# A two-layer streaming encoder on one Trainium2 core: the last residual added by tokens, and the sample's values in four column strips

## The chip, the core and the metric

The kernel runs on one core of a Trainium2 chip. A core has a matrix engine (TensorE, PE in the rows; PEld is its loading of stationary operands), a vector engine (VectorE, DVE), a scalar engine (ScalarE, ACT), GpSimd (POOL) and a queue that issues transfers (SyncE, SP). Each runs its own list of instructions in order and waits for the others through semaphores. SBUF holds tiles of 128 partitions. PE writes to PSUM, which here is eight banks of 512 fp32 columns on 128 partitions. The metric is device time in microseconds for one whole step, and the median of the timed runs is compared.

## What is computed

Two layers, each with a half-step feed-forward block, a mixer and another half-step feed-forward block. 256 prompt tokens and 32 sample tokens go through together, so there are 288 columns of tokens (T). Of the reference, the parts that the change touches:

```python
def half_step_ffn(x, g_pre, g_post, w_up, w_down):
    h = rms_norm(x, g_pre) @ w_up
    gate, up = h[..., :D_FF], h[..., D_FF:]
    y = (jax.nn.silu(gate) * up) @ w_down
    return x + 0.5 * rms_norm(y, g_post)

# in the sparse attention, for 8 heads of width 64
    att = jnp.einsum('thd,tkhd->thk', q, k_sel).astype(jnp.float32) * ATT_SCALE
    p = jax.nn.softmax(att, axis=-1).astype(v.dtype)
    return jnp.einsum('thk,tkhd->thd', p, v_sel)
```

The kernel does the selection of keys as a mask that is added to the logits. The sample's 32 queries see 544 keys (512 cached and 32 new ones).

## The kernel before

Activations stand by channels: `x` is eight chunks of 128 channels (partitions) by 288 tokens, and a weight matrix is the stationary operand. Each weight is split in two parts, `whi` by ScalarE (`split_hi`) and `wlo` by VectorE or GpSimd (`split_lo`), and each product is three matmuls of 288 columns (`triple`, L1395 to L1397). One unit is 128 output columns of a weight. PE goes through the units in order, and the other engines prepare weights some units ahead.

**The end of the program.** The last feed-forward block ends with `down_step(3, 5, 1, ...)`: two passes d = 0 and 1, each of six units (two output columns `col` in three parts of 8, 8 and 6 chunks of the inner dimension), which add up in PSUM banks 0 to 3. ScalarE saves each finished output (`save_y`: its square for the norm, and `y`). `sum_y` then adds the squares over channels for each token (L1414 and L1417, results in banks 5 to 7), `post_root` takes the root (L512), VectorE the reciprocal (L932, tile `rcol`, tokens on partitions). PE turns `rcol` so that it lies along the columns (L1435), with filler matmuls around it (`keep_busy`, L1406). VectorE then makes `upd = y * gain * r` for a chunk (L942) and adds it to `x` (L950), for eight chunks one after the other. PE turns the new `x` to tokens by rows (L1913: half a row of 512 channels for 128, 128 and 32 tokens, then the other half; n = 0 to 5), ScalarE copies each piece out of PSUM to `xrow` (L866), and SP sends it off (L467).

**The sample's attention in a mixer.** `logits(n)` does four heads: each head's queries (64 partitions by 32 columns) are the stationary operand and fill one strip of 32 PSUM partitions (L1757 and L1758). Heads 4n to 4n+3 are taken, so that neighbours lie in different halves of the 64-partition rows. `softmax_max`, `softmax_exp` and `softmax_norm` follow; the last multiplies the 544 probabilities by the reciprocal of their sum (L1207). `turn` transposes them (L1790, L1791). `values(n)` (L1809 and L1812) has the cached values as stationary operand (128 keys by 64 channels) and 32 columns of probabilities as the moving one: head after head fills one half of the partitions of bank 3, in two rounds of two heads. `save_att_sample` (L748) copies bank 3 into the sample's columns of `y`. PE's list around it: `conv(2, 0)`, `values(0)`, `logits_pair(6)`, `conv(2, 1)`, `values(2)`, `turn(4)`, `turn(5)`, `logits_pair(8)`, `conv(3, ..)`, `values(1)`, `turn(6)`, `turn(7)`, `conv_mean()`, `values(4)`, `turn(8)`, `turn(9)`, `values(6)`, `conv_var()`, `values(8)`, and then the output projection. `logits_pair` and `values(2..8)` belong to the prompt's heads, `conv` (L1730) to the convolution.

Of the kernel before, what the change touches and what calls it, by code (L numbers as in the profile page):

```python
# [18 lines left out]
P = 128  # L19
# [27 lines left out]

UP_STEPS = DFF // STRIP
# [42 lines left out]
def build(nc, ins, consts, outs):  # L91
    (y_prompt, y_sample, prompt_k, prompt_v, prompt_ki, prompt_conv,
     sample_k, sample_v, sample_ki, sample_conv) = outs
    with ExitStack() as ctx:
# [88 lines left out]
        probP = sb("probP", [P, 4, 384])  # L183
        assert at[0] <= kc_at
# [21 lines left out]
        wtlo = sb("wtlo", [P, KD, WIDX], F32R)  # L206
        assert at[0] <= proj_at + 24 * T * 4
# [117 lines left out]
        att_saved = sem("att_saved")  # L325
        rows_out = sem("rows_out")
# [3 lines left out]
        yT_done = sem("yT_done")  # L330
        yrow_ready = sem("yrow_ready")
# [15 lines left out]
        def _(sp):  # L347
# [126 lines left out]
        def _(act):  # L474
# [40 lines left out]
            def save_y(s, c, b, slot, unit):  # L515
# [4 lines left out]
                act.activation(y[:, bass.ds(c * T, T)], bank(b), ACT.Copy).then_inc(y_saved, 1)  # L520
# [5 lines left out]
            def ffn(f, s):  # L526
# [49 lines left out]

                def down_step(i, last):
                    for d in range(2):
                        for j in range(6):
                            if j >= 4:  # L580
                                save_y(s, 4 * i + 2 * d + j - 4, 2 * d + j - 4, j - 4, ud + 12 * i + 6 * d + j)
                            ahead(i, 6 * d + j, last)

# [30 lines left out]
            def mixer(m, s):  # L614
# [130 lines left out]

                def save_att_sample():
                    act.wait_ge(pv_done, 10 * m + 4)
                    act.activation(y[:, 4 * T:8 * T].rearrange("p (c t) -> p c t", c=4)[:, :, SEQ:T],  # L748
                                   bank(3, n=P).rearrange("p (c t) -> p c t", c=4), ACT.Copy).then_inc(att_saved, 1)
# [112 lines left out]
            for n in range(6):  # L862
                half, tt = divmod(n, 3)
                act.wait_ge(yT_done, n + 1)
                k = TOK[tt][1]
                act.activation(xrow[0:k, tt, half * 512:(half + 1) * 512], bank(n, slice(0, k), n=512),  # L866
                               ACT.Copy).then_inc(yrow_ready, 1)
# [3 lines left out]
        def _(dve):  # L871
# [55 lines left out]
            def residual(s, g, hq_next, g_next, last=None):  # L927
# [4 lines left out]
                dve.reciprocal(rcol[:], rcol[:]).then_inc(rcol_ready, 1)  # L932
                if last is not None:
# [20 lines left out]
                if hq_next is not None:  # L954
                    add(0)
                    dve.wait_ge(x_ready, 8 * (s + 1) + 1)
                    dve.tensor_scalar(hh[:, 0, :], x[:, 0, :], par[:, g_next:g_next + 1], None,  # L957
                                      ALU.mult).then_inc(hh_ready, 1)
                    gained(1)
                    low_x(hq_next, g_next, 0)  # L960
                    add(1)
                    for c in range(2, KD):
                        gained(c)
                        add(c)
                        low_x(hq_next, g_next, c - 1)
                        if c == 4 and last is not None:
                            split_last(*last, 1)
                    low_x(hq_next, g_next, KD - 1)
                else:
                    for c in range(KD):  # L970
                        if c < KD - 1:
                            gained(c + 1)
                        add(c)
# [62 lines left out]
            def mixer(m, s, g, hq_next, g_next):  # L1036
# [163 lines left out]
                def softmax_norm(n):  # L1200
# [4 lines left out]
                    link(dve.reciprocal(stat[:, c + 6:c + 6 + k], stat[:, c + 4:c + 4 + k]))  # L1205
# [755 lines left out]
```

## Time and profile before

| what | value |
|---|---|
| median of 3 runs | 1227.45 us (1227.16 to 1228.05) |
| profiled execution: its time | 1226.5 us |
| profiled execution: its span on the core | 1224.7 us |
| PE / PEld busy | 1212.2 us (99%) / 1157.7 us (95%) |
| VectorE / ScalarE / GpSimd busy | 799.1 us (65%) / 629.2 us (51%) / 144.4 us (12%) |

The span runs from the first instruction to the last on the core, and the profiled time has 1.8 us around it. Shares are of the span. PE's busy time is modelled and counts overlapping matmuls, so 99% does not say that PE does useful work all the time. Times in the rows below are in microseconds from the span's start.

### The profile page before, as it was taken

How to read it: one execution, taken by the hardware profiler on the slowest of the kernel's cores; microseconds unless marked ns; L12 is line 12 of the kernel's file. 1: busy time of each engine (PE TensorE's matmuls, PEld its weight loads, DVE VectorE, ACT ScalarE, POOL GpSimd, SP SyncE). 2: the span in 40 equal slices, each digit the busy share in tenths (PEclk: the TensorE clock that was granted, in tenths of full speed). 3: DMA queues.
4: the chain of work that ended last, by engine and by line, in shares of the span. 5: the costliest groups of instructions: out<-in, count | busy, mean ns of one | idle time of the engine just before them, and what ended most of it. 6: DMA issues, size and time to landing. Idle time of an engine off the chain costs nothing.

```text
span 1224.7 us, 24595 instructions
## 1 busy us (share of the span) xinstructions
PE 1212.2 (99%) x9497; PEld 1157.7 (95%) x9497; DVE 799.1 (65%) x1470; ACT 629.2 (51%) x1057; POOL 144.4 (12%) x85
## 2 busy tenths in 40 slices
PE   9999999999999999999999999999999999999997
PEld 8999999979869999999999999998896799999997
DVE  6766654779566866654487665448985677666543
ACT  5544444545856644444454444435475765444442
POOL 3000010066610000000000000003564000000000
PEclk9999999999999999999999999999999999999999
DMA  7554555535904355544535455455376044545451
GB/s 218 182 171 164 168 169 163 179 110 153 243 31 134 107 196 171 170 154 164 165 104 198 151 167 182 157 169 182 99 199 181 2 162 157 186 163 167 150 171 41
DMA packets 189270, 189.84 MB, mean 155 GB/s; under 512 B 9530, under 2 KB 185130, under 8 KB 189198
## 3 DMA queue, kind: packets, MB, share of 16 engines
q1 hardware_dynamic: 188366, 188.26, 48.3%
q8 instruction: 51, 0.84, 0.3%
q0 software_dynamic: 672, 0.51, 0.2%
q14 instruction: 21, 0.17, 0.0%
q10 hardware_dynamic: 160, 0.07, 0.0%
HBM read 179.21 MB, written 3.93 MB: 150 GB/s over the span
## 4 chain that ended last, share of the span: by engine, by line
PE 93%; DVE 3%; issue 1%; ACT 1%; DMA 1%; ACTq 0%; DVEq 0%
PE ps L1395 26%; PE ps L1397 26%; PE ps L1396 26%; PE ps L1730 3%; PE ps L1474 1%; PE ps L1475 1%; PE ps L1478 1%; DMA raw<-in_ffn_w_up 1%; DVE upd L942 1%; PE ps L1406 1%; PE ps L1772 1%; DVE x L950 1%; ACT whi L487 1%; PE ps L1794 0%; DVE wlo L883 0%
## 5 line engine op out<-in xcount | busy, mean ns | idle before, releaser
L883 DVE TENSOR_TENSOR wlo<-raw,whi 128x1024 fp32r<-128x1024 f32 (+1 forms) x285 | 341.7, 1200 | 287.5 <-ACT whi L487 282.8
L1395 PE MATMUL ps<-hh,wlo 128*128 128x288 f32 x1768 | 525.9, 297 | 2.1 <-DVE wdiag L1136 1.1
L1396 PE MATMUL ps<-hl,whi 128*128 128x288 f32 x1768 | 521.6, 295 | 0.0
L1397 PE MATMUL ps<-hh,whi 128*128 128x288 f32 x1768 | 519.9, 294 | 0.0
L487 ACT ACTIVATE whi<-raw 128x1024 fp32r<-128x1024 f32 (+1 forms) x329 | 339.8, 1035 | 244.4 <-PE ps L1397 228.4
L1395 PEld LDWEIGHTS ps<-hh,wlo 128*128 128x128 f32 x1768 | 331.3, 187 | 5.7 <-DVE wlo L883 1.9
L1397 PEld LDWEIGHTS ps<-hh,whi 128*128 128x128 f32 x1768 | 332.9, 188 | 0.0
L1396 PEld LDWEIGHTS ps<-hl,whi 128*128 128x128 f32 x1768 | 331.9, 188 | 0.3
L1395 PE MATMUL ps<-ghi,wlo 128*128 128x288 f32 x704 | 208.5, 296 | 0.0
L1396 PE MATMUL ps<-glo,whi 128*128 128x288 f32 x704 | 207.7, 295 | 0.0
L1397 PE MATMUL ps<-ghi,whi 128*128 128x288 f32 x704 | 207.0, 294 | 0.0
L1342 POOL TENSOR_TENSOR wlo<-raw,whi 128x1024 fp32r<-128x1024 f32 x48 | 114.7, 2398 | 629.2 <-ACT whi L487 629.2
L1397 PEld LDWEIGHTS ps<-ghi,whi 128*128 128x128 f32 x704 | 132.6, 188 | 0.0
L1396 PEld LDWEIGHTS ps<-glo,whi 128*128 128x128 f32 x704 | 132.1, 188 | 0.0
L1395 PEld LDWEIGHTS ps<-ghi,wlo 128*128 128x128 f32 x704 | 131.9, 187 | 0.0
L536 ACT ACTIVATE sil<-sil 128x288 f32<-128x288 f32 x88 | 38.8, 445 | 147.9 <-DVE sil L987 147.9
L543 ACT ACTIVATE ghi<-gt 128x288 f32 (+1 forms) x88 | 39.2, 445 | 36.1 <-DVE gt L1004 30.4
L1000 DVE TENSOR_TENSOR gt<-ps,rinv 128x288 f32<-128x288 f32 x88 | 40.0, 455 | 19.2 <-PE ps L1397 19.2
L987 DVE TENSOR_TENSOR sil<-ps,rinv 128x288 f32<-128x288 f32 x88 | 39.7, 455 | 14.4 <-PE ps L1397 13.0
L519 ACT ACTIVATE ysq<-ps 128x288 f32<-128x288 f32 x48 | 19.8, 412 | 46.5 <-PE ps L1397 46.5
L1474 PE MATMUL ps<-hh,wlo 128*128 128x288 f32 x152 | 42.1, 299 | 0.3 <-DVE hh L957 0.3
L1004 DVE TENSOR_TENSOR gt<-gt,sil 128x288 f32<-128x288 f32 x88 | 40.4, 459 | 3.0
(230 smaller groups left out, 1085.6 us busy)
## 6 DMA issues: line engine op xcount, KB each, us to landing
raw<-in_ffn_w_up SPq DMA_DIRECT2D x86, 1024.0 KB, 5.1
raw<-in_ffn_w_down SPq DMA_DIRECT2D x32, 1024.0 KB, 5.0
raw<-in_w_in SPq DMA_DIRECT2D x24, 1024.0 KB, 5.3
raw<-in_ffn_w_down SPq DMA_DIRECT2D x16, 768.0 KB, 4.2
raw<-in_w_out SPq DMA_DIRECT2D x8, 1024.0 KB, 5.9
rep<-ext SPq DMA_DIRECT2D x64, 86.5 KB, 3.9
raw<-in_ffn_w_up SPq DMA_DIRECT2D x4, 512.0 KB, 6.7
kc<-in_cache_k SPq DMA_DIRECT2D x2, 1024.0 KB, 8.2
```

Source lines behind the costliest of these rows:

```text
L487: act.activation(whi[:, split_slot, 0:n, :], raw[:, raw_slot, 0:n, half * P:(half + 1) * P], ACT.Copy).then_inc(hi_ready, 1)
L536: act.activation(sil[:, j * T:(j + 1) * T], sil[:, j * T:(j + 1) * T], ACT.Silu).then_inc(silu_ready, 1)
L543: act.activation(ghi[:, bass.ds((2 * i + j) * T, T)], gt[:, j * T:(j + 1) * T], ACT.Copy).then_inc(ghi_ready, 1)
L883: dve.tensor_tensor(wlo[:, split_slot, 0:n, :], raw[:, raw_slot, 0:n, cols], whi[:, split_slot, 0:n, :].bitcast(F32), ALU.subtract).then_i ...
L987: dve.tensor_tensor(sil[:, j * T:(j + 1) * T], bank(b0[j]), rinv[:], ALU.mult).then_inc(gr_ready, 1)
L1000: dve.tensor_tensor(gt[:, j * T:(j + 1) * T], bank(b0[2 + j]), rinv[:], ALU.mult).then_inc(up_ready, 1)
L1004: dve.tensor_tensor(gt[:, j * T:(j + 1) * T], gt[:, j * T:(j + 1) * T], sil[:, j * T:(j + 1) * T], ALU.mult).then_inc(gt_ready, 1)
L1342: pool.tensor_tensor(wlo[:, split_slot, :, :], raw[:, raw_slot, :, cols], whi[:, split_slot, :, :].bitcast(F32), ALU.subtract).then_inc(lo ...
L1395: pe.matmul(out, wlo[:, slot, k, :], hi, start=start, stop=False)
L1396: pe.matmul(out, whi[:, slot, k, :], lo, start=False, stop=False)
L1397: return pe.matmul(out, whi[:, slot, k, :], hi, start=False, stop=stop)
L1474: pe.matmul(bank(banks[rel]), wlo[:, rel, k, :], hh[:, k, :], start=(n == 0), stop=False)
```

## The change

Two edits that do not touch each other.

**The last residual by tokens.** In the last pass of the last down units, PE also turns the old `x`, ahead of a unit (`turn_x`: four transposes to each of six pieces, 16 ahead of part 0 and 8 ahead of part 1, into banks 4 to 7, all with 128 tokens), and ScalarE copies the pieces to a new tile `xout` (`save_x`). `save_y` multiplies `y` by the gain in its copy. After `sum_y`, which now waits for the six copies and ends behind L1417, PE turns `y` instead of `x` (24 transposes). VectorE then does one instruction for a piece, `xout = y_turned * rcol + xout`, with 512 columns and the reciprocal as it stands, by tokens. SP sends `xout` off. The turning of `rcol`, the filler matmuls at this place, the 16 VectorE instructions and ScalarE's six last copies are gone.

**The sample's values.** `logits(n)` takes heads n, n+2, n+4, n+6, which all lie in one half of the partitions. `values(n)` has the probabilities as stationary operand (128 keys by 32 queries) and 64 columns of values as the moving one; the four heads fill four strips of 32 partitions of bank 3 in one round. The probabilities stay as they are, and ScalarE multiplies by the reciprocal where it copies bank 3 to `attS` (`scale_sample`). PE turns `attS` (one transpose) into the other part of bank 3, and `save_att_sample` copies from there.

```diff
+OUT_BANK_X = (4, 5, 6, 7, 4, 5)
+OUT_BANK_Y = (0, 1, 2, 3, 4, 0)
...
-                    sp.dma_start(dst, xrow[0:n, tt, cols]).then_inc(y_out, 16)
+                    sp.dma_start(dst, xout[P - n:P, tt, cols]).then_inc(y_out, 16)
...
-                act.activation(y[:, bass.ds(c * T, T)], bank(b), ACT.Copy).then_inc(y_saved, 1)
+                act.activation(y[:, bass.ds(c * T, T)], bank(b), ACT.Copy, scale=scale).then_inc(y_saved, 1)
...
+                def save_x(n):
+                    half, tt = divmod(n, 3)
+                    act.wait_ge(xT_done, n + 1)
+                    act.activation(xout[:, tt, half * 512:(half + 1) * 512], bank(OUT_BANK_X[n], n=512),
+                                   ACT.Copy).then_inc(xrow_ready, 1)
+
                 def down_step(i, last):
                     for d in range(2):
                         for j in range(6):
...
                             ahead(i, 6 * d + j, last)
+                            if last and d:
+                                for n in ((0, 1), (2, 3), (), (), (4, 5), ())[j]:
+                                    save_x(n)
...
+                def scale_sample(n):
+                    act.wait_ge(pv_done, 10 * m + (1, 4)[n])
+                    act.wait_ge(p_ready, 10 * m + n + 1)
+                    act.activation(attS[:, n, :], bank(3, lo=HD * n, n=HD), ACT.Copy,
+                                   scale=stat[:, 8 * n + 6:8 * n + 7]).then_inc(attS_ready, 1)
+
                 def save_att_sample():
-                    act.wait_ge(pv_done, 10 * m + 4)
+                    act.wait_ge(attS_T, m + 1)
...
                 save_pT(4)
+                scale_sample(0)
                 softmax_exp(8)
                 softmax_exp(9)
                 sqrt_table()
                 save_conv(3)
+                scale_sample(1)
                 save_att_sample()
                 save_att(0)
...
                 dve.reciprocal(rcol[:], rcol[:]).then_inc(rcol_ready, 1)
+                if hq_next is None:
+                    return
...
-                    link(dve.reciprocal(stat[:, c + 6:c + 6 + k], stat[:, c + 4:c + 4 + k]))
+                    total = dve.reciprocal(stat[:, c + 6:c + 6 + k], stat[:, c + 4:c + 4 + k])
+                    if n < 2:
+                        total.then_inc(p_ready, 1)
+                        return
+                    link(total)
...
+            dve.wait_ge(rcol_ready, 3 * DEPTH)
+            for n in range(6):
+                half, tt = divmod(n, 3)
+                piece = xout[:, tt, half * 512:(half + 1) * 512]
+                dve.wait_ge(yT_done, n + 1)
+                dve.wait_ge(xrow_ready, n + 1)
+                dve.scalar_tensor_tensor(out=piece, in0=bank(OUT_BANK_Y[n], n=512), scalar=rcol[:, tt:tt + 1],
+                                         in1=piece, op0=ALU.mult, op1=ALU.add).then_inc(yrow_ready, 1)
...
+                if s == 3 * DEPTH - 1:
+                    pe.wait_ge(xrow_ready, 6)
                 pe.wait_ge(acc_ready, 9 * s + 9)
...
+            def turn_x(n):
+                half, tt = divmod(n, 3)
+                if n == 0:
+                    pe.wait_ge(x_ready, 8 * 3 * DEPTH)
+                elif n == 4:
+                    pe.wait_ge(xrow_ready, 2)
+                for c in range(4):
+                    last = pe.transpose(bank(OUT_BANK_X[n], lo=c * P, n=P),
+                                        x[:, 4 * half + c, SPAN0[tt]:SPAN0[tt] + P], ident[:])
+                last.then_inc(xT_done, 1)
...
+                            if f == 2 * DEPTH - 1 and i and d and col == 0:
+                                for n in ((0, 1, 2, 3), (4, 5), ())[part]:
+                                    turn_x(n)
...
+                        if n:
+                            pe.wait_ge(attS_ready, 2 * m + 1)
+                        for j in range(5):
+                            for j4 in range(4):
+                                o = bank(3, slice(32 * j4, 32 * j4 + 32), HD * n, HD)
+                                hc = slice((2 * j4 + n) * HD, (2 * j4 + n + 1) * HD)
+                                if j < 4:
+                                    pe.matmul(o, probT[:, n, j * P + 32 * j4:j * P + 32 * j4 + 32], vc[:, j, hc],
+                                              start=(j == 0), stop=False)
+                                else:
+                                    last = pe.matmul(o, probT[0:DEC, n, 512 + 32 * j4:544 + 32 * j4], vrow[0:DEC, 2, hc],
+                                                     start=False, stop=True)
...
                 turn(7)
+                pe.wait_ge(attS_ready, 2 * (m + 1))
+                pe.transpose(bank(3, lo=P, n=P), attS[:].rearrange("p n d -> p (n d)"), ident[:]).then_inc(attS_T, 1)
                 conv_mean()
...
+            s = 3 * DEPTH - 1
             for n in range(6):
                 half, tt = divmod(n, 3)
...
+                if n == 0:
+                    pe.wait_ge(y_saved, 8 * s + 7)
+                elif n == 3:
+                    pe.wait_ge(y_saved, 8 * s + 8)
+                elif n == 5:
+                    pe.wait_ge(yrow_ready, 1)
                 for c in range(4):
...
+                    o = (4 * half + c) * T + SPAN0[tt]
+                    last = pe.transpose(bank(OUT_BANK_Y[n], lo=c * P, n=P), y[:, o:o + P], ident[:])
```

PE's list at the end of the program, before, from the last matmul of the last down unit on:

```order
L1397 MATMUL ps<-ghi,whi 128x288
L1414 MATMUL ps<-ones,acc 128x1 x3
L1417 MATMUL ps<-ones,ysq 128x1 x3
L1406 MATMUL ps<-ident,ones 128x128 x2
L1435 MATMUL ps<-ident,rcol 128x128 x3
L1406 MATMUL ps<-ident,ones 128x128 x6
L1913 MATMUL ps<-ident,x 128x128 x8
L1913 MATMUL ps<-ident,x 32x128 x4
```

The same place in the changed kernel (its lines have other numbers; L1427 to L1429 are the three matmuls of `triple`):

```order
L1427 MATMUL ps<-ghi,wlo 128x288
L1428 MATMUL ps<-glo,whi 128x288
L1429 MATMUL ps<-ghi,whi 128x288
L1448 MATMUL ps<-ones,acc 128x1 x3
L1451 MATMUL ps<-ones,ysq 128x1 x3
L1969 MATMUL ps<-ident,y 128x128 x24
```

The turns of `y` stand right behind the sum of squares. The turns of `x` have moved up PE's list, 16 of them six units ahead of the end, to this place, and 8 more to a second one, four units ahead of the end:

```order
L1427 MATMUL ps<-ghi,wlo 128x288
L1428 MATMUL ps<-glo,whi 128x288
L1429 MATMUL ps<-ghi,whi 128x288
L1554 MATMUL ps<-ident,x 128x128 x16
L1427 MATMUL ps<-ghi,wlo 128x288
```

In a mixer, PE's list before, from `values(2)` to `conv_mean`:

```order
L1828 MATMUL ps<-pairT,vrow 64x128 x6
L1794 MATMUL ps<-ident,probP 128x128 x6
L1772 MATMUL ps<-proj 128x128 x2
L1772 MATMUL ps<-proj 128x256 x2
L1730 MATMUL ps<-rep_109,wconv 32x318 x32
L1809 MATMUL ps<-probT,vc 64x32 x8
L1812 MATMUL ps<-probT,vrow 64x32 x2
L1809 MATMUL ps<-probT,vc 64x32 x8
L1812 MATMUL ps<-probT,vrow 64x32 x2
L1794 MATMUL ps<-ident,probP 128x128 x6
L1739 MATMUL ps<-acc,ones 128x288
```

And in the changed kernel:

```order
L1821 MATMUL ps<-proj 128x256 x2
L1780 MATMUL ps<-rep_110,wconv 32x318 x32
L1858 MATMUL ps<-vc,probT 32x64 x16
L1861 MATMUL ps<-vrow,probT 32x64 x4
L1843 MATMUL ps<-ident,probP 128x128 x6
L1923 MATMUL ps<-ident,attS 128x128
L1789 MATMUL ps<-acc,ones 128x288
```

The number of matmuls for the values is the same; two rounds have become one, and one transpose stands ahead of `conv_mean`.

## Rows read from the trace of the kernel before

**Rows 1.** The page's head: span, and busy time of each engine.

```profile
span 1224.7 us, 24595 instructions
PE 1212.2 (99%) x9497; PEld 1157.7 (95%) x9497; DVE 799.1 (65%) x1470; ACT 629.2 (51%) x1057; POOL 144.4 (12%) x85
```

**Rows 2.** Stretches: busy time (instructions) of PE, PEld, DVE, ACT, POOL; PE clock.

```profile
1195.00:1200.00 5.00, 5.00 (x40) 5.00 (x39) 1.70 (x2) 1.56 (x2) 0.00 (x0) 1.00 0.00 0
...
1212.90:1217.00 4.10, 1.26 (x12) 1.07 (x10) 3.95 (x9) 0.00 (x0) 0.00 (x0) 0.93 0.02 4
1217.00:1220.00 3.00, 2.82 (x12) 2.15 (x12) 2.91 (x7) 1.29 (x3) 0.00 (x0) 0.53 0.10 40
1220.00:1222.00 2.00, 1.53 (x12) 1.21 (x12) 0.11 (x1) 1.63 (x4) 0.00 (x0) 1.00 0.65 236
```

**Rows 3.** Timeline of the end: start, duration, instruction, [idle before, who ended it].

```profile
1210.22 0.72 PE L1414 MATMUL ps<-ones,acc 128*128 128x1 f32 x6
...
1211.58 0.69 PE L1406 MATMUL ps<-ident,ones 128*128 128x128 f32 x4
...
1212.05 0.18 DVE L932 RECIPROCAL rcol<-rcol 128x3 f32<-128x3 f32 x1 [3.12 <-ACT rcol L512]
...
1212.93 0.94 DVE L942 SCALAR_TENSOR_TENSOR upd<-y,par,ps 128x288 f32<-128x288 f32 x2 [0.70 <-PE ps L1435]
...
1217.04 2.82 PE L1913 MATMUL ps<-ident,x 128*128 128x128 f32 x12 [2.88 <-DVE x L950]
...
1220.16 1.53 PE L1913 MATMUL ps<-ident,x 128*128 128x128 f32 x12 [0.30 <-DVE x L950]
...
1220.86 1.54 ACT L866 ACTIVATE xrow<-ps 128x512 f32<-128x512 f32 x3 [0.37 <-PE ps L1913]
```

**Rows 4.** Timeline, first mixer: 16 transposes between projection units, and the matmul behind.

```profile
271.92 1.98 PE L1701 MATMUL ps<-ident,kc 128*128 128x128 f32 x16
273.65 0.38 PE L1395 MATMUL ps<-hh,wlo 128*128 128x288 f32 x1
273.87 0.30 PE L1396 MATMUL ps<-hl,whi 128*128 128x288 f32 x1
```

**Rows 5.** Timeline: VectorE over 512 PSUM columns; ScalarE's wait in the last down units.

```profile
333.81 2.05 DVE L1231 TENSOR_SCALAR vrow<-ps,rtok 128x512 f32<-128x512 f32 x3
...
1208.02 0.41 ACT L519 ACTIVATE ysq<-ps 128x288 f32<-128x288 f32 x1 [7.89 <-PE ps L1397]
```

**Rows 6.** Timeline of PE in the first mixer.

```profile
321.82 1.08 PE L1757 MATMUL ps<-kTs,proj 64*32 64x512 f32 x8
...
327.35 2.35 PE L1730 MATMUL ps<-rep,wconv 128*32 128x318 f32 x32
...
344.55 0.66 PE L1809 MATMUL ps<-probT,vc 128*64 128x32 f32 x16
...
345.14 0.30 PE L1812 MATMUL ps<-probT,vrow 32*64 32x32 f32 x4
...
345.37 0.66 PE L1809 MATMUL ps<-probT,vc 128*64 128x32 f32 x16
...
346.20 0.93 PE L1772 MATMUL ps<-proj 64*128 64x128 f32 x8
...
361.90 0.52 PE L1794 MATMUL ps<-ident,probP 128*128 128x128 f32 x3 [0.92 <-DVE pairT L1221]
```

**Rows 7.** Timeline of VectorE and ScalarE in the first mixer.

```profile
347.15 0.29 DVE L1194 CUSTOM_DVE_ANT_0 probP<-ps,score 128x128 f32<-128x128 f32 x1 [3.24 <-PE ps L1772]
...
357.07 0.65 ACT L721 ACTIVATE y<-ps,par 128x256 f32<-128x256 f32 x2
...
358.56 0.44 ACT L756 ACTIVATE hh<-y 128x288 fp32r<-128x288 f32 x1
...
359.74 1.55 DVE L1268 SCALAR_TENSOR_TENSOR y<-ps,y 128x288 f32<-128x288 f32 x4 [0.25 <-PE ps L1741]
```

**Rows 8.** The second mixer: ScalarE's copy of the sample's result.

```profile
958.67 0.28 ACT L748 ACTIVATE y<-ps 128x128 f32<-128x128 f32 x1 [0.72 <-PE ps L1812]
```

More of the change, by code:

```diff
@@ L183, in build @@
         probP = sb("probP", [P, 4, 384])
+        attS = sb("attS", [P, 2, HD])
         assert at[0] <= kc_at
@@ L206, in build @@
         wtlo = sb("wtlo", [P, KD, WIDX], F32R)
+        assert at[0] <= proj_at + 24 * T * 4
+        at[0] = proj_at + G * T * 4
+        xout = sb("xout", [P, 3, D])
         assert at[0] <= proj_at + 24 * T * 4
@@ L513, in post_root, with save_y @@
                                bias=epsc[:, 1:2] if half_step else epsc[:, 0:1], scale=k / D).then_inc(root_ready, 1)
-            def save_y(s, c, b, slot, unit):
+            def save_y(s, c, b, slot, unit, scale=1.0):
                 act.wait_ge(w_used, unit + 1)
@@ L861, in _ @@
                 ffn(2 * l + 1, 3 * l + 2)
[L862 to L867, printed above, removed]
         @block.vector
@@ L953, in residual @@
                 gained(0)
[L954 to L973, printed above, removed]
+                add(0)
+                dve.wait_ge(x_ready, 8 * (s + 1) + 1)
+                dve.tensor_scalar(hh[:, 0, :], x[:, 0, :], par[:, g_next:g_next + 1], None,
+                                  ALU.mult).then_inc(hh_ready, 1)
+                gained(1)
+                low_x(hq_next, g_next, 0)
+                add(1)
+                for c in range(2, KD):
+                    gained(c)
+                    add(c)
+                    low_x(hq_next, g_next, c - 1)
+                    if c == 4 and last is not None:
+                        split_last(*last, 1)
+                low_x(hq_next, g_next, KD - 1)
             def ffn(f, s, g, hq_next, g_next):
@@ L1751, in logits @@
                     b = 2 * n
+                    r = slice(n * HD, (n + 1) * HD)
                     for j in range(4):
-                        h = 4 * n + j
-                        r = slice((h % 2) * HD, (h % 2 + 1) * HD)
                         o = slice(32 * j, 32 * j + 32)
-                        q = proj[r, (Q + h // 2) * T + SEQ:(Q + h // 2 + 1) * T]
-                        pe.matmul(bank(b, o, n=PAST), q, kTs[r, h // 2, 0:PAST], start=True, stop=True)
-                        last = pe.matmul(bank(b + 1, o, n=DEC), q, kTs[r, h // 2, PAST:SKEYS], start=True, stop=True)
+                        q = proj[r, (Q + j) * T + SEQ:(Q + j + 1) * T]
+                        pe.matmul(bank(b, o, n=PAST), q, kTs[r, j, 0:PAST], start=True, stop=True)
+                        last = pe.matmul(bank(b + 1, o, n=DEC), q, kTs[r, j, PAST:SKEYS], start=True, stop=True)
                     last.then_inc(s_done, 1)
@@ L1801, in values @@
                         pe.wait_ge(vrow_ready, 3 * m + 3)
-                        for pair in (0, 2):
-                            for j in range(5):
-                                for j4 in (pair, pair + 1):
-                                    h = 4 * n + j4
-                                    o = bank(3, slice((h % 2) * HD, (h % 2 + 1) * HD), 32 * (h // 2), DEC)
-                                    hc = slice(h * HD, (h + 1) * HD)
-                                    if j < 4:
-                                        pe.matmul(o, vc[:, j, hc], probT[:, n % 2, j * P + 32 * j4:j * P + 32 * j4 + 32],
-                                                  start=(j == 0), stop=False)
-                                    else:
-                                        last = pe.matmul(o, vrow[0:DEC, 2, hc],
-                                                         probT[0:DEC, n % 2, 512 + 32 * j4:544 + 32 * j4],
-                                                         start=False, stop=True)
+                        if n:
[10 more added lines that the diff above has]
+                                                     start=False, stop=True)
                         last.then_inc(pv_done, 1)
```

16 lines of the change are left out of this document (11 added, 5 removed).

## Prediction

> **What bounds the kernel now.** I read the page's head first. PE is busy for 99% of the span, VectorE for 65% and ScalarE for 51% [rows 1]. Busy is not the same as bound, so the next view is the busy time by stretches [rows 2]. In the last down units PE and its weight loading are busy for all 5.00 us of 5.00 at the full clock (1.00, that is 2.4 GHz and not 1.2), while VectorE works 1.70 us and ScalarE 1.56. There PE alone sets the time, and an instruction put between its matmuls is paid in full.
>
> At the end it is the other way round. In the timeline [rows 3] the last down matmuls give way to L1414 at 1210.22, and the span ends at 1224.7: 14.5 us. VectorE's reciprocal is done at 1212.23, its chain of 16 additions starts at 1212.93, and the last turns of x can't start before 1220.16. PE waits 2.88 us for L950, and its clock falls meanwhile: 0.53 granted in the stretch 1217 to 1220 [rows 2], so that the first twelve turns take 2.82 us and the second twelve 1.53.
>
> In the mixer the picture is mixed. PE's list runs with few gaps, but VectorE waits 3.24 us for `logits_pair(6)` at 347.15 [rows 7], and later PE itself waits 0.92 us for VectorE at 361.90 [rows 6]. So up to `logits_pair(6)` PE leads, and behind it a chain through VectorE and ScalarE runs nearly as late as PE.
>
> **The end, step by step.** All counted from L1414 (1210.22).
> - Until the first new VectorE instruction. The reciprocal ends 2.0 us behind L1414 as before. The turns of `y` take the place of L1406, 1.36 behind [rows 3]. Transposes follow each other at 0.108 us (sixteen from 271.92 to 273.65 [rows 4]), so the first piece is complete at about 1.36 + 3 x 0.108 + 0.3 = 2.0 too. With a hand-over, 2.1. The other 20 turns come at 0.43 a piece, faster than VectorE takes them.
> - Six VectorE instructions of 512 columns. The trace has none of this form. The nearest row is L1231, 512 columns out of PSUM: three in 2.05 us [rows 5], so six in 4.1. For a floor, four of L1268, which add PSUM to SBUF, take 1.55 us for 288 columns [rows 7]; scaled by columns that is again 0.69 each, and no less than 0.39. For a ceiling, the two L942 in 0.94 us [rows 3], which also read a scalar from a tile: 0.47 for 288 columns, 0.84 scaled, 5.0 for six. I take 4.1, since L1231 has the right size.
> - From the last piece to the end: ScalarE's last copy ends at 1222.40 (1220.86 + 1.54 [rows 3]) and the span at 1224.7. These 2.3 us are the transfer's issue, landing and the close, and stay.
>
> Sum 2.1 + 4.1 + 2.3 = 8.5 us in place of 14.5: **6.0 us gained** (5.1 with the ceiling).
>
> The price is the turning of `x`, 24 transposes between units where PE sets the time: 24 x 0.108 = 2.6 us. Leaving such a block, the matmul behind the first comes 0.22 us later (273.65 to 273.87 [rows 4]) where 0.13 is usual (some 40 in 5.00 us [rows 2]). With 0.09 for each way in and out of two blocks, **3.0 us lost**. If nothing is lost at the seams it is 2.6.
>
> The work beside it. Six copies by ScalarE (about 0.51 each, three in 1.54 [rows 3]) lie in its wait of 7.89 us ahead of 1208.02 [rows 5], except the last two, which stand behind the save that starts there: 1208.02 + 0.8 for the two saves + 1.1 ends at about 1209.9, just ahead of L1414, which now waits for them. If that cover is gone, 0.1 to 0.5 us are due, and the norm and everything behind it wait. The gain in `save_y` costs ScalarE some 0.1 us a piece, and the turn that needs the last piece is the thirteenth, over 2.5 us behind L1414. PE's new wait for two copies ahead of the second block has `turn_x(4)` and four units behind it; the copies start one unit earlier, a unit is 24 matmuls of 0.13 (3.1 us), and a weight split and two copies need about 2.
>
> **The mixers, step by step.**
> - `logits`: the same instructions in other strips. I count 0. The eight L1757 of a call (four in the code, two each in the trace) run side by side now. At the 0.108 us for 128 columns of [rows 4] one of 512 takes 0.43, eight in turn 3.5; the row has 1.08 [rows 6].
> - `values`: a call takes 344.55 to 346.20, 1.65 us: two rounds of 0.82 (the second starts at 345.37), each 0.59 of L1809 and 0.23 for L1812 and the change of shape [rows 6]. In a round, two strips have eight L1809 each. Afterwards four strips have eight each, with 64 columns moving and 32 loaded where 32 moved and 64 were loaded. That four strips over all 128 partitions go side by side is shown by the convolution: 32 L1730 of 318 columns in 2.35 us [rows 6], where at the rate just used one takes 0.27 and 32 in turn 8.6: nearly four at a time. So one round, 0.82: **0.8 us less on PE for each of two calls in a mixer**. Bounds: nothing, if the dispatch of small matmuls is what limits, and 0.8.
> - What of it counts. `values(0)` stands ahead of `logits_pair(6)`, for which VectorE waits [rows 7]: all of its 0.8 us moves the chain. `values(1)` ends at about 357.9 in the first mixer, where ScalarE is busy with L721 until 357.7 [rows 7]: next to nothing to gain. In the second mixer ScalarE waits 0.72 us for it [rows 8].
> - What is added there: a `scale_sample` (about 0.28 us, as L748 [rows 8]), PE's turn of `attS` (0.1 and some 0.25 until it is handed over), both ahead of `save_att_sample`, on the way to L756 and to VectorE's L1268, which had only 0.25 us to spare [rows 7]. PE's wait for `attS` has `conv_mean` queued behind it. In the first mixer this eats what `values(1)` gives; in the second some 0.2 us are left. The other `scale_sample` lies in a wait of ScalarE.
> - The two multiplications by the reciprocal that VectorE drops (544 columns) count 0: VectorE waits for PE's next logits behind them, and again for 3.24 us at 347.15 [rows 7].
>
> So 0.8 + 1.0 = **1.8 us gained**, with bounds from 0 to 1.5 a mixer (both calls, less a turn).
>
> Together -6.0 + 3.0 - 1.8 = -4.8 us. The profiled execution took 1226.5 us (span 1224.7); it becomes 1221.7. The median is 0.95 above that execution, so I say **1222.6**.
>
> **A rule that speaks against it.** When PE had nothing but turns of `x` from 1217 on, the clock stood at 0.53 on average until 1220 and at 1.00 from 1220 to 1222 [rows 2]: it rose while turns alone were running. The Trainium skill, TensorE: Matmul & The Clock Gate, Part 4: PE-mode transpose, says that transposes do not count as PE activity in the same way, so that the full clock does not engage for them. By that rule blocks of 16 and 8 turns could let the clock fall among the down units; by the row they do not. The trace here disagrees with the page, so the sum stays as it is.
>
> **Rivals.**
> - *The clock falls at the turns of `x`.* Price: the fall at the end lasted about 0.57 + 2.8 = 3.4 us ((1 - 0.93) x 2 x 4.1 and (1 - 0.53) x 2 x 3.0 [rows 2]); PE would lose half of that, 1.7 us: 1224.3. Against it: the same rows, and sixteen turns in a row at 0.108 in the mixer [rows 4]. The sentence of the skill above is what speaks for it. 6 in 100.
> - *Nothing from the mixers.* VectorE's and ScalarE's chain takes over, or `values` isn't shorter: 1224.4. For it: the 0.92 us that PE waits already [rows 6]. 14 in 100.
> - *PE leads all the way through the mixer:* 1.5 each, 1221.4. For it: ScalarE's 0.72 [rows 8]. 10 in 100.
> - *The transfers hold the end.* About 1.2 MB leave in pieces 0.68 us apart; at the 236 GB/s of 1220 to 1222 [rows 2] they need 5 us from about 3.8 behind L1414, and with 0.7 to close that is 9.5 and not 8.5: 1223.6. 6 in 100.
> - *Slower: strips that share one half of the partitions take turns.* Now neighbouring heads lie in different halves; afterwards all four of a `logits` call lie in one, and no row shows that with 64 partitions. If the four L1757 pairs went one after another, a call took the 3.5 us in place of 1.08; four calls cost 9.7 us: 1232.3. It decides from 1.2 us a call on (4.8 / 4). Against it: L1730, which shares all partitions [rows 6]. 5 in 100.
> - *Unforeseen, with the time left about where it was:* 4 in 100.
>
> That leaves 55 in 100 for the forecast (its own range 1221.8 to 1223.6). Differences under 0.2% (2.45 us) can't be told from none here. The first four cases and the forecast are faster by more, but two of them lie within 0.7 us of the line, and I move 4 of their 100 to the same: 0.87 faster, 0.08 same, 0.05 slower. The range goes from 1220.7 (PE leads, and no loss at the seams) to 1225.0.
>
> **What would show it.** In the changed profile: 24 turns of `x` at 0.11 us and a granted clock of 1.00 around them; L1414's counterpart 3.0 us later than the other shifts make it; six VectorE instructions at 0.68; 8.5 us from the sum of squares to the end; a `values` call of about 0.82 us; VectorE's first L1268 of a mixer 0.8 to 1.0 us nearer to `values(0)`. The prediction fails if a `logits` call grows over 1.08, if PE stands between the blocks of turns, or if the six instructions are far apart.

## Result, and the profile after

The changed kernel took **1220.33 us** (median of 4 runs, 1220.1 to 1221.1) against 1227.4 us (1227.16 to 1228.05) on the same chip: ratio 0.9942, with an interval from 0.993 to 0.9954. It is faster, as forecast, but by 7.1 us and not by 4.8, and lies 0.4 us under the lower end of the range.

The page's head after, as [rows 1]:

```profile
span 1219.3 us, 24612 instructions
...
PE 1208.4 (99%) x9504; PEld 1155.1 (95%) x9504; DVE 794.7 (65%) x1456; ACT 630.0 (52%) x1061; POOL 144.1 (12%) x85
```

The span of this execution is 5.4 us shorter. To see what the change did and what merely differs between two executions, I cut the program at landmarks that both kernels have: the second weight matmul, the first matmuls of `logits(0)`, of `values(0)` and of the output projection, and the first matmul of each sum of squares.

| stretch | before | after | difference |
|---|---|---|---|
| start to second weight matmul | 11.58 | 12.42 | +0.83 |
| `logits(0)` to `values(0)`, each mixer | 22.73, 22.74 | 22.60, 22.60 | -0.13, -0.14 |
| `values(0)` to output projection, first mixer | 20.59 | 19.79 | -0.80 |
| the same, second mixer | 20.60 | 19.36 | -1.24 |
| last but one to last sum of squares | 218.41 | 221.03 | +2.62 |
| last sum of squares to end | 14.47 | 8.19 | -6.28 |

The rows that the change touches add up to -5.97 us. The head (start to second weight matmul), which it does not touch, was 0.83 us longer in this execution; the other stretches together were 0.3 us shorter.

Where the head differs is seen on PE's timeline, before:

```profile
1.47 4.02 PE L1897 MATMUL ps<-fill 128*128 128x512 f32 x10 [1.47 <-DVE fill L1294]
...
5.58 1.15 PE L1537 MATMUL ps<-ident,xrow 128*128 128x128 f32 x6
```

And after:

```profile
1.47 4.64 PE L1947 MATMUL ps<-fill 128*128 128x512 f32 x10 [1.47 <-DVE fill L1318]
...
6.23 1.33 PE L1587 MATMUL ps<-ident,xrow 128*128 128x128 f32 x6
```

The same ten filler matmuls take 4.02 us in one and 4.64 in the other, and the turns behind them 1.15 and 1.33. After, the fillers from the second on stand 0.43 us apart; before, the last three come 0.25 and 0.23 apart, about half of that. So it is the clock: in the trace, the first entry of the granted clock (1.00) begins 4.66 us after the start in the profile before and 6.65 in the one after. Behind the turns both heads run alike.

The timeline of the end after, to be held against [rows 3]:

```profile
1211.09 0.72 PE L1448 MATMUL ps<-ones,acc 128*128 128x1 f32 x6
...
1212.44 2.82 PE L1969 MATMUL ps<-ident,y 128*128 128x128 f32 x24
...
1212.91 0.17 DVE L956 RECIPROCAL rcol<-rcol 128x3 f32<-128x3 f32 x1 [3.12 <-ACT rcol L522]
1213.17 4.04 DVE L1365 SCALAR_TENSOR_TENSOR xout<-ps,rcol,xout 128x512 f32<-128x512 f32 x6
1213.95 3.62 SPq L477 DMA_DIRECT2D out<-xout  x6
```

The first of VectorE's six instructions starts 2.08 us behind the sum of squares, the six stand back to back and take 4.04 us, and 2.07 us remain to the end of the span. VectorE waits for PE no longer. The second block of turns of `x`, on PE's timeline, eight in 1.04 us:

```profile
1199.02 1.04 PE L1554 MATMUL ps<-ident,x 128*128 128x128 f32 x8
```

ScalarE's copies of `x`, on its own timeline:

```profile
1196.83 1.07 ACT L590 ACTIVATE xout<-ps 128x512 f32<-128x512 f32 x2
...
1200.03 1.07 ACT L590 ACTIVATE xout<-ps 128x512 f32<-128x512 f32 x2
...
1209.58 1.09 ACT L590 ACTIVATE xout<-ps 128x512 f32<-128x512 f32 x2
```

The last two end at 1210.67, ahead of L1448 at 1211.09, which waits for them. Stretches after (columns as in [rows 2]):

```profile
1192.50:1195.00 2.50, 2.50 (x21) 2.50 (x20) 1.23 (x1) 0.32 (x1) 0.00 (x0) 1.00 0.02 6
1199.00:1200.50 1.50, 1.50 (x15) 1.50 (x14) 0.35 (x1) 1.23 (x2) 0.00 (x0) 1.00 0.00 0
1211.00:1213.00 2.00, 2.00 (x19) 1.98 (x19) 0.09 (x1) 1.06 (x3) 0.00 (x0) 1.00 0.00 0
1213.00:1217.30 4.30, 2.26 (x21) 2.02 (x19) 4.13 (x7) 0.00 (x0) 0.00 (x0) 1.00 0.50 186
```

The granted clock is 1.00 behind the first block of turns of `x` (from 1192.5) and over the second (first two rows), and from the sum of squares to VectorE's last instruction (last two). In the last row PE has work for only 2.26 us of 4.30.

PE's timeline in the first mixer after, as [rows 6]:

```profile
322.65 1.08 PE L1806 MATMUL ps<-kTs,proj 64*32 64x512 f32 x8
...
343.64 1.79 PE L1780 MATMUL ps<-rep,wconv 128*32 128x318 f32 x24
345.25 0.63 PE L1858 MATMUL ps<-vc,probT 128*32 128x64 f32 x32
345.81 0.31 PE L1861 MATMUL ps<-vrow,probT 32*32 32x64 f32 x8
346.05 0.93 PE L1821 MATMUL ps<-proj 64*128 64x128 f32 x8
...
361.79 0.52 PE L1843 MATMUL ps<-ident,probP 128*128 128x128 f32 x3 [1.09 <-DVE pairT L1245]
```

A `logits` call (L1806) still takes 1.08 us. A `values` call takes 0.80 us (345.25 to 346.05), where it took 1.65. And it starts 0.18 us before the modelled end of the convolution ahead of it (343.64 + 1.79), where before it was 0.07 (342.57 + 2.05 against 344.55). The convolution works in strips of 32 output partitions too, where the old `values` had strips of 64, and the first `values` matmuls now come 0.1 us sooner. That the equal form is the reason is not shown: no run changes the form alone. Farther down, PE's wait for `pairT` has grown from 0.92 [rows 6] to 1.09: part of what PE saved is handed back there.

### The profile page after: what moved, and what is told of

Its sections match the earlier page's. It is cut to its first block, busy times and chain, and to the rows that moved or that the text cites. A ratio compares the mean times of both kernels' runs of the same rounds, so it can differ in the third digit from the quotient of the medians.

```text
span 1219.3 us, 24612 instructions
## 1 busy us (share of the span) xinstructions
PE 1208.4 (99%) x9504; PEld 1155.1 (95%) x9504; DVE 794.7 (65%) x1456; ACT 630.0 (52%) x1061; POOL 144.1 (12%) x85
## 4 chain that ended last, share of the span: by engine, by line
PE 94%; DVE 3%; ACT 1%; issue 1%; DMA 0%; DVEq 0%; ACTq 0%
PE ps L1427 27%; PE ps L1429 26%; PE ps L1428 26%; PE ps L1780 2%; PE ps L1510 1%; PE ps L1511 1%; PE ps L1514 1%; PE ps L1438 1%; PE ps L1821 0%; DMA raw<-in_ffn_w_up 0%; PE ps L1670 0%; PE ps L1947 0%; PE ps L1451 0%; PE ps L1659 0%; PE ps L1843 0%
## 5 line engine op out<-in xcount | busy, mean ns | idle before, releaser
L1427 PE MATMUL ps<-hh,wlo 128*128 128x288 f32 x1768 | 526.6, 298 | 1.8 <-DVE wdiag L1156 0.8
L1429 PE MATMUL ps<-hh,whi 128*128 128x288 f32 x1768 | 520.8, 295 | 0.0
L1427 PEld LDWEIGHTS ps<-hh,wlo 128*128 128x128 f32 x1768 | 331.7, 188 | 5.5 <-DVE wlo L907 1.9
L1429 PEld LDWEIGHTS ps<-hh,whi 128*128 128x128 f32 x1768 | 333.5, 189 | 0.0
L1427 PE MATMUL ps<-ghi,wlo 128*128 128x288 f32 x704 | 208.9, 297 | 0.0
L1429 PE MATMUL ps<-ghi,whi 128*128 128x288 f32 x704 | 207.4, 295 | 0.0
L1429 PEld LDWEIGHTS ps<-ghi,whi 128*128 128x128 f32 x704 | 132.8, 189 | 0.0
L1427 PEld LDWEIGHTS ps<-ghi,wlo 128*128 128x128 f32 x704 | 132.1, 188 | 0.0
```

Source lines behind the costliest of these rows:

```text
L1427: pe.matmul(out, wlo[:, slot, k, :], hi, start=start, stop=False)
L1429: return pe.matmul(out, whi[:, slot, k, :], hi, start=False, stop=stop)
```

## Experiments

"Before" and "changed" below are the two kernels as they are; ratios are to the kernel before, timed on the same chip in the same session. Stage lengths are measured between the landmarks of the table.

**Each part alone, and both kernels once more.** `tail_only` has the last residual by tokens and the old values, so of the change these lines and all that belong to them:

```diff
+            dve.wait_ge(rcol_ready, 3 * DEPTH)
+            for n in range(6):
...
+                                turn_x(n)
```

`values_only` has the other part:

```diff
+                                o = bank(3, slice(32 * j4, 32 * j4 + 32), HD * n, HD)
+                                hc = slice((2 * j4 + n) * HD, (2 * j4 + n + 1) * HD)
```

`after_again` and `before_again` are the two kernels without an edit.

> The change to the last residual alone; the sample's values as before. Theory A (the parts add up as the two profiles show them: 2.62 us lost to the turns of x, 6.27 us gained behind the sum of squares, and the rest of the measured 7.1 us is how far single executions differ): 3.6 us faster than before, ratio 0.9970. Theory B (the last residual is worth more than its rows, and carries the missing 0.8 us): 4.4 us or more, ratio under 0.9965. What I had predicted for this part: 3.0 us.

> The sample's values in four strips alone; the last residual as before. Theory A: 0.9 us in the first mixer and 1.3 to 1.6 in the second as in the profile, 2.2 to 2.6 us together, ratio 0.9980. Theory B (the values are worth more than their rows, for example through the weights' arrival later on): 3.2 us or more, ratio under 0.9975. What I had predicted for this part: 1.8 us, 0.9985.

> The changed kernel once more, with more rounds. Theory A: 6.2 us faster (0.9950), and a profile in which the first matmul on weights starts at another time than the 12.42 us of the first one. Theory B: 7.1 us (0.9942) again.

> The kernel before once more, as a control: ratio 1.000 within its interval. Theory A: in its profile the first matmul on weights does not start at 11.58 us as in the first profile of it but up to 0.9 us later, with everything behind shifted by as much. Theory B: it starts at 11.58 again.

| kernel | median us (range) | ratio, interval | start to weights | mixers | last two sums | end |
|---|---|---|---|---|---|---|
| `tail_only` | 1223.59 (1222.84 to 1228.25) | 0.9971, 0.9962 to 0.998 | 12.59 | 20.60, 20.69 | 221.02 | 8.16 |
| `values_only` | 1224.41 (1223.99 to 1225.67) | 0.9975, 0.9966 to 0.9985 | 11.81 | 19.79, 19.36 | 218.41 | 14.48 |
| `after_again` | 1220.68 (1220.36 to 1221.7) | 0.9949, 0.9936 to 0.9961 | 11.77 | 19.79, 19.37 | 221.03 | 8.20 |
| `before_again` | 1226.94 (1226.44 to 1228.19) | 0.9995, 0.9986 to 1.0003 | 12.44 | 20.60, 20.60 | 218.41 | 15.42 |

The parts add by their stages: 2.3 us from the values and 3.7 from the residual, against 5.97 together, and apart from the head each stage moves by more than 0.1 us only where its part was made. One of the eleven runs of `tail_only` took 1228.25 us, the others 1223.75 or less. The ratios multiply to 0.9946, but `values_only` gained 3.0 us by its median, 0.7 more than its stages. Its end is the old one, yet five of its nine runs have a mean clock (granted, over the whole run) of 1.000, which none of the kernel before has (0.997 to 0.999), and its profile shows the clock up over the first twelve turns of `x`, where the kernel before has 0.53 [rows 2]:

```profile
1214.80:1217.80 3.00, 1.53 (x12) 1.21 (x12) 2.90 (x7) 1.54 (x3) 0.00 (x0) 1.00 0.26 102
```

So a part of its gain may lie in the clock of the end, which the next lines explain; why the clock stayed up there, no run shows. `after_again` gained 6.3 us by its ratio, not the 7.1 of the first measurement. The head of an unchanged kernel is 11.58 us in one execution and 12.44 in another, so it belongs to neither part. What I had not expected stands in the last cell. The end of the kernel before took 15.42 us here and 14.47 in the first profile, with the same instructions. Stretches of `before_again` around its end:

```profile
1214.50:1218.60 4.10, 1.21 (x11) 1.02 (x10) 3.96 (x10) 0.17 (x1) 0.00 (x0) 0.97 0.00 0
1218.60:1221.60 3.00, 2.12 (x11) 1.44 (x10) 2.13 (x5) 1.61 (x3) 0.00 (x0) 0.50 0.49 186
1221.60:1223.60 2.00, 2.00 (x10) 1.41 (x8) 0.00 (x0) 1.19 (x2) 0.00 (x0) 0.50 0.12 38
```

And its last turns of `x` on PE's timeline:

```profile
1217.74 2.24 PE L1913 MATMUL ps<-ident,x 128*128 128x128 f32 x12 [2.89 <-DVE x L950]
1220.86 2.82 PE L1913 MATMUL ps<-ident,x 128*128 128x128 f32 x12 [0.88 <-DVE x L950]
```

In the first profile the clock was back at 1.00 from 1220 on, and the last twelve turns took 1.53 us [rows 2, 3]. Here it stayed at 0.50 until they were done, and they took 2.82. The last twelve are the ones that the output waits for.

**Keeping the clock up at the end of the kernel before.** Fillers on PE while VectorE adds `x`:

```diff
             for n in range(6):
                 half, tt = divmod(n, 3)
+                if n == 0:
+                    keep_busy(11, 7)
+                elif n == 3:
+                    keep_busy(4, 7)
                 pe.wait_ge(x_ready, 8 * 6 + 4 * (half + 1))
```

> The kernel before, with eleven more filler matmuls on PE while VectorE adds the last x (ahead of the first turn) and four more ahead of the fourth turn; nothing else differs. Theory C (the end of the kernel before is one of two lengths, 14.5 or 15.4 us, by the clock that PE is granted for its last twelve turns, and the profiled execution had the short one): with PE kept at work the clock stays at 1.00, the end is 14.5 us in every execution, the executions with a mean clock of 0.997 vanish, and the median falls by 0.5 to 0.9 us, to about 1226.6 (ratio 0.9994). Theory H (single executions differ only in the head, 11.6 or 12.4 us to the first weight matmul): the clock of the end makes no difference, the median stays at 1227.3 and the spread of some 2 us stays too.

1227.05 us (1226.46 to 1227.72, 11 runs) against 1227.88 (1226.38 to 1228.72, 15 runs): ratio 0.9996, with an interval from 0.9987 to 1.0005. The medians differ by 0.83 us, as theory C has it, but the interval holds no difference too, so the ratio decides nothing. The single runs do. All 11 with fillers have a mean clock of 1.000. Of the 15 without, eight have 0.997 and took 1227.88 us or more, and seven have 0.998 or 0.999 and took 1227.34 or less: the upper group is gone with the fillers. (In the sessions of the other runs the border is less sharp: one execution with 0.997 took 1226.96 and one with 0.998 took 1227.95.) In the profile the end took 14.48 us, with the turns at full speed:

```profile
1217.09 1.53 PE L1917 MATMUL ps<-ident,x 128*128 128x128 f32 x12 [0.42 <-DVE x L950]
1218.46 1.06 PE L1406 MATMUL ps<-ident,ones 128*128 128x128 f32 x8
1220.22 1.53 PE L1917 MATMUL ps<-ident,x 128*128 128x128 f32 x12 [0.70 <-DVE x L950]
```

So theory C holds for about 1 us of the spread of the kernel before. 1226.46 to 1227.72 remains, about as much as the heads of all profiles differ (11.58 to 12.74 us).

**The seams of the turns of x.** Six blocks of four, one ahead of each of the last six units; the waits for banks and ScalarE's copies are moved to match:

```diff
-                            if f == 2 * DEPTH - 1 and i and d and col == 0:
-                                for n in ((0, 1, 2, 3), (4, 5), ())[part]:
-                                    turn_x(n)
+                            if f == 2 * DEPTH - 1 and i and d:
+                                turn_x(2 * part + col)
```

> The changed kernel with the 24 turns of the old x as six blocks of four, one ahead of each of the last six units, in place of blocks of 16 and 8. Theory A (a turn costs 0.109 us and going from weight matmuls to turns and back costs nothing): the last two sums of squares stay 221.03 us apart and the time stays at 1220.5. Rival (each way in or out costs 0.09 us, as the prediction had it): eight more ways, 221.75 us apart.

1220.84 us (1220.75 to 1221.09; ratio 0.9944, 0.9931 to 0.9958). The last two sums of squares stand 220.98 us apart, 0.05 less than with two blocks. Theory A holds: eight more ways in and out cost nothing.

**VectorE's multiplications put back.**

```diff
                     total = dve.reciprocal(stat[:, c + 6:c + 6 + k], stat[:, c + 4:c + 4 + k])
-                    if n < 2:
-                        total.then_inc(p_ready, 1)
-                        return
                     link(total)
...
-                    act.activation(attS[:, n, :], bank(3, lo=HD * n, n=HD), ACT.Copy,
-                                   scale=stat[:, 8 * n + 6:8 * n + 7]).then_inc(attS_ready, 1)
+                    act.activation(attS[:, n, :], bank(3, lo=HD * n, n=HD),
+                                   ACT.Copy).then_inc(attS_ready, 1)
```

> The changed kernel with the sample's probabilities multiplied by the reciprocal on VectorE again, as before (544 columns, 0.5 to 0.75 us each, four in all), and without the scale in ScalarE's copy. Theory A (VectorE waits for PE behind them, so that leaving them out gave nothing): time and both mixers as in the changed kernel, 1220.5 (ratio 0.9945), values(0) to the output projection 19.8 and 19.4 us. Rival: the missing multiplications are what gave the 0.5 us more than forecast in the mixers; then this kernel is 0.5 to 2.5 us slower than the changed one.

1221.23 us (1220.79 to 1221.56; ratio 0.9947, 0.9933 to 0.996), mixers 19.70 and 19.37 us, end 8.21: no stage is longer. The median lies 0.3 to 0.9 us above those of the changed kernel, which by itself would not rule the rival out; the heads differ by as much. The multiplications lie ahead of a wait for PE, which shrinks from 1.07 us without them to 0.53 with them. VectorE's timeline in this kernel:

```profile
330.25 0.50 DVE L1228 TENSOR_SCALAR prob<-prob,stat 128x544 f32<-128x544 f32 x1
331.29 0.29 DVE L1214 CUSTOM_DVE_ANT_0 probP<-ps,score 128x128 f32<-128x128 f32 x1 [0.53 <-PE ps L1818]
```

**Strips one after the other.**

```diff
-                        for j in range(5):
-                            for j4 in range(4):
+                        for j4 in range(4):
+                            for j in range(5):
```

> The changed kernel with the values' twenty matmuls issued strip after strip (five for one head, then five for the next), where they go round the four strips; same matmuls, same result. Theory A (the gain of a call comes from four strips working side by side): a call grows from 0.80 us to about 2.8 us (40 records in the trace at the 0.07 us that a strip's next one takes), and PE's list from values(0) to the output projection grows by 2 us or more in each mixer. Rival (the gain comes from operands that are cheaper the other way round, 64 columns moving and 32 loaded): a call stays near 0.8 us.

One run, 1230.89 us. A call is 3.12 us (345.31 to 348.43; about 2.8 was expected), four times 0.78; PE's timeline:

```profile
345.31 0.61 PE L1858 MATMUL ps<-vc,probT 128*32 128x64 f32 x8
345.85 0.29 PE L1861 MATMUL ps<-vrow,probT 32*32 32x64 f32 x2
346.07 0.63 PE L1858 MATMUL ps<-vc,probT 128*32 128x64 f32 x8
...
348.43 0.93 PE L1821 MATMUL ps<-proj 64*128 64x128 f32 x8
```

`values(0)` to the output projection takes 24.02 us in both mixers, 4.2 and 4.7 more than in the changed kernel. Theory A holds: 32 records of L1858 go in 0.63 us when four strips take turns, and eight of one strip take the same 0.63. (In this order each matmul also adds to the place that the one ahead of it wrote; the run does not separate that from the shared strip.) Two calls that are longer by 2.3 us each are paid nearly in full. Of two that are shorter by 0.85 each, 0.7 and 1.15 us came out in the two mixers (the -0.94 and -1.38 below, less 0.23 for the sooner starts).

**Where the turns of x cost less.** If PE has 2 us to spare at the end and none among the down units, the turns belong at the end. `x_late` moves three pieces there, as below, and `x_late_two` the last two alone, in the same way; banks, waits and ScalarE's copies are moved to match. `after_third` is the changed kernel, timed beside `x_late_two`.

```diff
-                                for n in ((0, 1, 2, 3), (4, 5), ())[part]:
+                                for n in ((0, 1, 2), (), ())[part]:
...
                 elif n == 5:
                     pe.wait_ge(yrow_ready, 1)
+                if n == 2:
+                    turn_x(3)
+                elif n == 3:
+                    pe.wait_ge(root_ready, 2 * s + 2)
+                    turn_x(4)
+                elif n == 4:
+                    turn_x(5)
                 for c in range(4):
```

> The changed kernel with three of the six pieces of the old x (12 of 24 turns) moved from the last down units to behind the sum of squares, between the turns of y; ScalarE's copies of them move there too. Theory A (a turn costs its 0.109 us where PE sets the time and nothing where VectorE does, as the last part of the program is paced by six VectorE instructions of 0.67 us): the distance between the last two sums of squares falls by 12 x 0.109 = 1.3 us to 219.7, the end grows by 0 to 0.3 us to 8.2 to 8.5, and the time is 1219.4 against 1220.5 of the changed kernel (ratio to before 0.9935). Rival: the 36 turns and ScalarE's copies pace the end themselves; it grows by 1 us or more and nothing is left (ratio 0.9945).

> The changed kernel with two of the six pieces of the old x (8 of 24 turns) moved behind the sum of squares, so that the second block among the down units is gone. Theory A (VectorE paces the end as long as PE has no more than about 32 turns there; with 36 the last of them came 0.37 us late): the last two sums of squares stand 220.16 us apart (0.87 less than in the changed kernel), the end stays at 8.2 us, and the time is 0.87 us below the changed kernel's, about 1219.7. Rival (the end grew because ScalarE's copies or the other order of the turns held VectorE, not the number of turns): the end is 8.4 to 8.6 us again, and 0.5 us or less is left.

> The changed kernel once more, as the measure beside the one with two late pieces. 1220.5 us (ratio 0.9945), end 8.2 us, 221.03 us between the last two sums of squares; its executions differ by up to 1.5 us, by when the first weight matmul starts.

| kernel | median us (range) | ratio, interval | start to weights | last two sums | end |
|---|---|---|---|---|---|
| `x_late` | 1220.19 (1219.4 to 1220.49) | 0.9938, 0.9924 to 0.9951 | 11.75 | 219.71 | 8.57 |
| `x_late_two` | 1220.67 (1220.47 to 1220.84) | 0.9944, 0.9931 to 0.9958 | 12.74 | 220.15 | 8.22 |
| `after_third` | 1220.95 (1220.42 to 1221.17) | 0.9946, 0.9932 to 0.9959 | 12.19 | 221.03 | 8.20 |

By stages both are as theory A has them: 1.32 us less against 0.37 more, and 0.88 less against 0.02 more. In `x_late` VectorE's six instructions take 4.41 us instead of 4.04: the fourth and the fifth start late, each just behind the last turn of its piece of `y`. With 32 turns they are back at 4.05. VectorE in `x_late_two`:

```profile
1212.64 4.05 DVE L1368 SCALAR_TENSOR_TENSOR xout<-ps,rcol,xout 128x512 f32<-128x512 f32 x6
```

By the times the gain is not shown. The median of `x_late` is the lowest of all kernels, 0.1 to 0.8 us below the three medians of the changed kernel, that of `x_late_two` lies among them, and all intervals overlap. The head, 11.75 us in one profile and 12.74 in the other, is enough to hide 0.9 us. The stages say that `x_late` is 0.95 us better than the changed kernel; the times can't confirm it.

## Why the prediction was right and wrong

**The steps that failed are "the median is 0.95 above that execution, so I say 1222.6" and three sizes in the sum.** The first took the distance between one profiled execution and the median for something that the change leaves alone. That execution had the shortest head of all 13 profiles (11.58 us) and the shorter end of the kernel before (14.47 us). The second profile of the same kernel, 1228.19 us, lies 1.7 us above it: 0.86 in the head and 0.95 in the end. In the single runs, eight of 15 have the longer end, if the mean clock tells the two apart. The change removes PE's wait of 2.9 us ahead of turns that the output needs, and with it the longer end: in all eight profiles of kernels with the new end, `x_late` apart, the end is 8.16 to 8.22 us. The head still differs from execution to execution.

What the runs show in place of the 0.95: the first execution less the rows that moved is 1226.5 - 5.97 - 0.3 = 1220.2, and the three medians of the changed kernel lie 0.1, 0.5 and 0.7 above it (1220.33, 1220.68, 1220.95). How much of the 0.95 was end and how much head is not shown; the median of `before_warm`, whose profile has the shorter end, is still 0.55 above that execution. The range carried the same step: its lower end (PE leads, no loss at the seams) is 1226.5 - 6.4 = 1220.1 by its rows, under the measured 1220.33, and 1221.05 with the 0.95; the 1220.7 that I wrote follows from neither. The row was in front of me: a clock of 0.53 at the end [rows 2] is a state that need not come out the same each time.

**The sum was 1.2 us too small: 5.97 and not 4.8.** Without the 0.95 the forecast would have been 1221.7, still 1.4 us above the measured median. All parts of the sum had the right sign and place.
- *The end, -6.0:* -6.28. The start (2.1) was 2.08 and the six instructions (4.1) 4.04, so that the nearest row of the right size, L1231, was the right one and the ceiling of 5.0 was not. The last part (2.3) was 2.07; why it is 0.2 less, no run shows (in `before_again`, behind the longer end, it was 2.03).
- *The turns of x, +3.0:* +2.62, that is 24 x 0.109. The 0.09 for each way in and out was mis-sized: it is 0, as six blocks cost no more than two. So the later start that I read at the seam [rows 4] costs nothing in sum.
- *The mixers, -1.8:* -0.94 and -1.38. The first call gave 0.85 as forecast (0.8). Missing was the sooner start behind the convolution: 0.13 us at the first call of a mixer and 0.10 at the second, 0.46 us in the two mixers. From `values(1)` to the output projection the first mixer lost 0.15 (8.93 to 9.08 us; forecast: nothing gained) and the second won 0.29 (8.94 to 8.65; forecast 0.2). The 0.15 is no more than what executions differ by: an unchanged first mixer lost as much in `before_warm` (9.09 us there), and the changed one came to 9.24 in `turns_spread` and `x_late`. PE's longer wait for `pairT`, 1.09 us and 1.37 us where it was 0.92, is what the rival "nothing from the mixers" had in mind; it takes part of the gain and not all of it.
- *At nothing:* `logits` (1.08 us before and after), VectorE's dropped multiplications (`mult_kept`) and ScalarE's copies (0.4 us ahead of the wait) did cost and give nothing.

**The rivals.** The clock did not fall at the turns of `x`: 1.00 behind the first block and over the second. On the sentence of the Trainium skill, TensorE: Matmul & The Clock Gate, Part 4: PE-mode transpose, the runs say less than I made of them. My row showed a clock that rose while only turns ran [rows 2]; in `before_again` only turns ran, too, with a wait of 0.88 us between, and it did not rise. So one execution speaks against the sentence and the other does not. What the changed kernel shows is a clock of 1.00 over 16 and 8 turns among weight matmuls, and over 24 behind the sum of squares. Slower strips are out: a `logits` call did not grow, and `strips_in_turn` shows what it would have looked like, 3.12 us a call. Nor was the price of that rival far off: 3.5 us for a call in turn, worked out from transposes, against these 3.12. The transfers did not hold the end: 2.07 us from the last instruction to the end, no more than before. PE leading all the way would have been 1.5 in each mixer; the second came to 1.38.

## What to carry to other kernels

Ask of each profile which part of it may come out otherwise next time: a stretch in which the granted clock falls belongs to such parts, and a difference between one execution and the median should be traced to its place before it is carried over to another kernel. Put work that must be done into the stretch where its engine waits: by the stages, the same turn cost 0.109 us among the down units and nothing in the residual, up to some 32 of them, though the times are too wide apart to confirm it. Small matmuls that go round the four strips run side by side; the same matmuls strip after strip took four times as long here (3.12 us a call and 0.80).

## What the runs showed of the hardware

- The end of the kernel before has two lengths with the same instructions, 14.47 us and 15.42 us, by whether the granted clock is back at 2.4 GHz (1.00) or still at 1.2 GHz (0.50) for the last twelve turns. Where it did not fall at all, the end took 14.48 us (`values_only`, `before_warm`).
- The time from the start to the second weight matmul differs between executions of the same code, 11.58 to 12.74 us over the profiles here, with the moment at which the clock rises. In the eleven traces that have an entry of the granted clock, the first one (1.00) begins 4.66 to 7.50 us after the start, and the later it begins the longer the head is: 4.66 with 11.58, 5.82 with 12.12 (`turns_spread`), 6.65 with 12.42, 7.50 with 12.74 (`x_late_two`). What sets that moment, no run shows.
- One column strip took 0.78 us for its five matmuls, and four strips in rotation 0.80 us for twenty.
